# A decoder block on one core: the last product in two column halves, its square sums on VectorE, and two weight sums made earlier

**Profile.** One profiled execution on the slowest core, in us unless ns is written; L12 is line 12 of the kernel. 1 busy time (PEld: TensorE's weight loads), 2 busy tenths in 40 slices (PEclk: granted clock), 3 DMA queues, 4 the chain that ended last, 5 costly groups with the idle time before them and its releaser, 6 DMA issues.

```text
span 780.2 us, 9927 instructions
## 1 busy us (share of the span) xinstructions
PE 766.6 (98%) x3640; PEld 641.7 (82%) x3640; DVE 527.1 (68%) x881; ACT 365.1 (47%) x609; POOL 62.7 (8%) x115
## 2 busy tenths in 40 slices
PE   7999999999999999999999999999999999999995
PEld 6888888888888888888888998888888788878874
DVE  5723667787776336885635769845895579758897
ACT  4522656665656734232325545544443344334533
POOL 2000000122323003000001200000000000000004
PEclk9999999999999999999999999999999999999998
DMA  8333232221222631426331453136003720162005
GB/s 296 103 115 107 60 103 68 68 81 56 83 79 82 189 106 57 119 71 243 108 108 55 162 183 115 51 128 227 27 1 89 255 88 1 55 219 105 0 1 108
DMA packets 92156, 81.34 MB, mean 104 GB/s; under 512 B 2896, under 2 KB 77648, under 8 KB 92112
## 3 DMA queue, kind: packets, MB, share of 16 engines
q1 hardware_dynamic: 90864, 79.70, 31.7%
q0 software_dynamic: 576, 1.05, 1.0%
q10 hardware_dynamic: 672, 0.01, 0.0%
HBM read 77.60 MB, written 3.15 MB: 103 GB/s over the span
## 4 chain that ended last, share of the span: by engine, by line
PE 96%; DVE 1%; DMA 1%; ACT 0%; DVEq 0%; issue 0%; POOL 0%; SPq 0%; ACTq 0%; POOLq 0%
PE acc L1414 28%; PE acc L1416 28%; PE acc L1415 28%; PE aux L1415 2%; PE aux L1416 2%; PE aux L1414 2%; PE aux L1527 1%; PE aux L1526 1%; DMA g_pre<-in_norm_mix_pre 1%; PE aux L1536 1%; PE aux L1601 1%; PE acc L1555 1%; PE acc L1552 1%; PE aux L1509 1%; PE aux L1456 1%; DVE x L974 0%
## 5 line engine op out<-in xcount | busy, mean ns | idle before, releaser
L1414 PE MATMUL acc<-actB_hi,w_hi 128*128 128x512 f32 (+1 forms) x544 | 207.2, 381 | 0.8 <-DVE sum L1357 0.8
L1416 PE MATMUL acc<-actB_hi,w_lo 128*128 128x512 f32 (+1 forms) x544 | 205.3, 377 | 0.0
L1415 PE MATMUL acc<-actB_lo,w_hi 128*128 128x512 f32 (+1 forms) x544 | 205.0, 377 | 0.0
L955 DVE TENSOR_TENSOR w_lo<-w_raw,w_hi 128x1024 fp32r<-128x1024 f32 x72 | 87.7, 1223 | 83.2 <-ACT w_hi L673 82.6
L1414 PEld LDWEIGHTS acc<-actB_hi,w_hi 128*128 128x128 f32 x544 | 102.4, 188 | 19.7 <-DVE w_lo L1233 1.6
L1416 PEld LDWEIGHTS acc<-actB_hi,w_lo 128*128 128x128 f32 x544 | 102.4, 188 | 19.0
L1415 PEld LDWEIGHTS acc<-actB_lo,w_hi 128*128 128x128 f32 x544 | 102.5, 188 | 18.1
L673 ACT ACTIVATE w_hi<-w_raw 128x1024 fp32r<-128x1024 f32 x72 | 75.5, 1052 | 71.1 <-PE acc L1416 68.8
L1414 PE MATMUL acc<-w_hi,actB_hi 128*128 128x512 f32 x160 | 62.7, 392 | 1.4 <-DVE actB_lo L965 1.3
L1416 PE MATMUL acc<-w_hi,op_lo 128*128 128x512 f32 x160 | 63.5, 397 | 0.0
L1415 PE MATMUL acc<-w_lo,op_hi 128*128 128x512 f32 x160 | 63.4, 396 | 0.0
(11 more groups left out here) (192 smaller groups left out, 1296.9 us busy)
## 6 DMA issues: line engine op xcount, KB each, us to landing
w_raw<-in_w_in SPq DMA_DIRECT2D x44, 512.0 KB, 3.8
w_raw<-in_w_ff_in SPq DMA_DIRECT2D x32, 512.0 KB, 4.1
down_raw<-in_w_ff_out SPq DMA_DIRECT2D x16, 1024.0 KB, 6.7
w_raw<-in_w_b SPq DMA_DIRECT2D x8, 512.0 KB, 3.6
w_raw<-in_w_a SPq DMA_DIRECT2D x8, 512.0 KB, 3.7
w_raw<-in_w_o SPq DMA_DIRECT2D x8, 512.0 KB, 3.9
x<-in_x SPq DMA_DIRECT2D x4, 512.0 KB, 7.7
x<-in_x SPq DMA_DIRECT2D x1, 2048.0 KB, 8.6
```

Of the source, the lines that this page charges most:

```text
L955: nc.vector.tensor_tensor(w_lo[:, j], w_raw[:, j], w_hi[:, j].bitcast(F32), ALU.subtract).then_inc(lo_made, 1)
L1414: nc.tensor.matmul(o, a_hi, b_hi, start=first, stop=False)
L1415: nc.tensor.matmul(o, a_hi, b_lo, start=False, stop=False)
L1416: return nc.tensor.matmul(o, a_lo, b_hi, start=False, stop=last)
```

**Timings so far.**

- median of 3 runs: 781.8 us (780.94 to 783.09)
- the profiled execution: 781.92 us, its span 780.2 us
- TensorE matmuls, busy: 766.6 us (98% of the span)
- VectorE, busy: 527.1 us (68%)
- ScalarE, busy: 365.1 us (47%)
- GpSimd, busy: 62.7 us (8%)
- granted TensorE clock, mean: 0.997
- chain that ended last, share of TensorE: 96%

**Task.**

```python
def rms_norm(x, g):
    xf = x.astype(jnp.float32)
    y = xf * lax.rsqrt(jnp.mean(xf * xf, axis=-1, keepdims=True) + EPS)
    return (y * g.astype(jnp.float32)).astype(x.dtype)
...
    h = rms_norm(x, norm_mix_pre)
    proj = h @ w_in
...
    merged = jax.nn.sigmoid(gate_a) * (a @ w_a) + jax.nn.sigmoid(gate_b) * (att @ w_b)
    x = x + rms_norm(merged @ w_o, norm_mix_post)
    hf = rms_norm(x, norm_ff_pre)
    ff = jnp.square(jax.nn.relu(hf @ w_ff_in)) @ w_ff_out      # 1024 -> 4096 -> 1024
    return x + rms_norm(ff, norm_ff_post)
```

**Patch.** The last product (P2, part 1, of the last chunk) is computed as two halves of 256 columns, the left one into its old bank and the right one into bank 2 of `acc`; VectorE merges each half, and sums its squares itself with `tensor_tensor_reduce`, whose starting value is the sum so far (GpSimd's half with EPS for the left, the left's result for the right), so that GpSimd does only the power. The addition of `x1` for the left columns of tile 0 moves from behind the last merge to between the halves. ScalarE squares `sum6` before it rounds the last unit. In each chunk T3a and T3b follow T1a and T1b at tiles 2 and 4 (counted from 0; before at tile 6 and behind the first product's low part). In the chunks 1 and 2 the low part made during P2 comes after the first of its two merges. The low parts of the four sum operands move to a tensor of their own, `op_lo_sums`, in the lower region of SBUF, and `g_ff_post` moves to the upper.

```diff
-SUMS = ["T1a", "T1b", "T3a", "T2a", "T2b", "T3b", "T4a", "T4b"]
+SUMS = ["T1a", "T3a", "T1b", "T3b", "T2a", "T2b", "T4a", "T4b"]
...
-            op_hi, g_ff_post = group(a, [("op_hi", [P, PAIRS, 7, 2 * P], F32R), ("g_ff_post", [P, D], F32)])
+            op_hi, op_lo_sums = group(a, [("op_hi", [P, PAIRS, 7, 2 * P], F32R),
+                                          ("op_lo_sums", [P, PAIRS, 4, 2 * P], F32R)])
...
             def ff_half(tiles, squared):
                 pool.wait_ge(ff_squared, squared)
-                after(nc.gpsimd.tensor_scalar(ssq_eps[:, 1, tiles], ssq[:, 5, tiles], EPS, None, ALU.add))
+                nc.gpsimd.tensor_scalar(ssq_eps[:, 1, tiles], ssq[:, 5, tiles], EPS, None, ALU.add).then_inc(half_ready, 1)
...
             ff_half(slice(1, 2), 7)
-            ff_rstd(1, 8)
+            pool.wait_ge(last_squared, 2)
+            power(4, 1, rstd_ff)
...
+                    if c == CHUNKS - 1 and name == "P4":
+                        for p in range(2):
+                            ff_square(p, sum6[:, p], 1, 2 + p)
                     hi_ahead(product_item(c, name, 1))
                     if c == CHUNKS - 1 and name == "P3":
                         for p in range(2):
-                            ff_square(p, sum6[:, p], 1, 2 + p)
-                        for p in range(2):
                             ff_square(2 + p, sum4[:, p], 0, 2 + p)
-            for p in range(2):
-                ff_square(4 + 2 * p, sum1[:, p], 1, p)
-                ff_square(5 + 2 * p, sum2[:, p], 0, p)
+            ff_square(4, sum1[:, 0], 1, 0)
+            ff_square(5, sum2[:, 0], 0, 0)
+            ff_square(6, sum1[:, 1], 1, 1)
...
                         if n == 2:
                             weight_sum(c, "T1a")
+                            weight_sum(c, "T3a")
                         if n == 4:
                             weight_sum(c, "T1b")
-                        if n == 6:
-                            weight_sum(c, "T3a")
+                            weight_sum(c, "T3b")
...
-                    lo_ahead(item(c, at))
-                    for made in {8: ["T3b"], 10: ["T4b"]}.get(at, []):
-                        weight_sum(c, made)
+                    if name != "P2" or c == 0 or last:
+                        lo_ahead(item(c, at))
+                    if at == 10:
+                        weight_sum(c, "T4b")
                     if 0 < c and not last and name in ROTATING:
                         dst = {"P1": sum1, "P6": sum6, "P4": sum4, "P2": sum2}[name]
                         for p in range(2):
                             bank_done(name, p)
                             nc.vector.tensor_tensor(dst[:, p], acc[:, p], dst[:, p], ALU.add).then_inc(taken, 1)
+                            if name == "P2" and p == 0:
+                                lo_ahead(item(c, at))
...
-            bank_done("P2", 1)
-            merge(sum2[:, 1], acc[:, 1], sum2[:, 1], signal=ff_ready)
+            for part, bank in ((0, 1), (1, 2)):
+                cols = slice(part * 2 * P, (part + 1) * 2 * P)
+                bank_done("P2", 1 if part else "left")
+                merge(sum2[:, 1, cols], acc[:, bank, cols], sum2[:, 1, cols], signal=ff_ready)
+                dve.wait_ge(ff_ready, 8 + part)
+                if part == 0:
+                    dve.wait_ge(half_ready, 3)
+                else:
+                    dve.wait_ge(last_squared, 1)
+                so_far = ssq[:, 4, 1:2] if part else ssq_eps[:, 1, 1:2]
+                total = var_eps[:, 4, 1:2] if part else ssq[:, 4, 1:2]
+                nc.vector.tensor_tensor_reduce(ff_act[:, 1, cols], sum2[:, 1, cols], sum2[:, 1, cols], 1.0 / D, so_far,
+                                               ALU.mult, ALU.add, total).then_inc(last_squared, 1)
+                if part == 0:
+                    add_x1(0, 0)
             gain(sum2[:, 1], 0, 1)
-            add_x1(0, 0)
             add_x1(1, 1)
             add_x1(1, 0)
...
+            def last_product(half):
+
+                cols = slice(half * 2 * P, (half + 1) * 2 * P)
+                bank = acc[:, 1, cols] if half == 0 else acc[:, 2, cols]
+                for j in range(PAIRS):
+                    r = product_item(CHUNKS - 1, "P2", j // 2)
+                    left, tokens = LEFT["P2"], slice(P, 2 * P)
+                    hi, lo = moving(w_hi, r % SLOTS)[:, j % 2, cols], moving(w_lo, r % SLOTS)[:, j % 2, cols]
+                    m = product(bank, (op_hi[:, j, left, tokens], op_lo[:, j, left, tokens]), (hi, lo),
+                                j == 0, j == PAIRS - 1)
+                return m
```

More of the change, by code:

```diff
@@ L175, in _pe_counts @@
         for c, name in LAST_TWO:
+            u = U_FF + product_item(c, name, 1)
+            if (p, name) == (1, "P2"):
+                n += 1
+                bank_done[u, "left"] = n
             n += 1
-            bank_done[U_FF + product_item(c, name, 1), p] = n
+            bank_done[u, p] = n
     return unit_done, bank_done
@@ L295, in hybrid_block @@
         with ExitStack() as a:
-            op_hi, g_ff_post = group(a, [("op_hi", [P, PAIRS, 7, 2 * P], F32R), ("g_ff_post", [P, D], F32)])
-        ctx.enter_context(nc.sbuf_tensor("region_a", [P, 2 * KT * S], F32))
+            op_hi, op_lo_sums = group(a, [("op_hi", [P, PAIRS, 7, 2 * P], F32R),
+                                          ("op_lo_sums", [P, PAIRS, 4, 2 * P], F32R)])
+        ctx.enter_context(nc.sbuf_tensor("region_a", [P, PAIRS * 11 * 2 * P], F32))
         w_raw = keep("w_raw", [P, SLOTS, UNIT])
@@ L353, in hybrid_block @@
                     ("junk_wo", [P, D], F32), ("g_mix_post", [P, D], F32), ("g_ff_pre", [P, D], F32)])
-            sum1, sum6, sum4, sum2, s_raw, ff_act, op_lo, down_raw = group(a, [
+            sum1, sum6, sum4, sum2, s_raw, ff_act, op_lo, g_ff_post, down_raw = group(a, [
                 ("sum1", [P, 2, COL], F32), ("sum6", [P, 2, COL], F32), ("sum4", [P, 2, COL], F32),
                 ("sum2", [P, 2, COL], F32), ("s_raw", [P, 4, 2 * P], F32), ("ff_act", [P, 4, S], F32),
-                ("op_lo", [P, PAIRS, 7, 2 * P], F32R), ("down_raw", [P, PAIRS, 2, D], F32)])
+                ("op_lo", [P, PAIRS, 3, 2 * P], F32R), ("g_ff_post", [P, D], F32), ("down_raw", [P, PAIRS, 2, D], F32)])
         with ExitStack() as a:
-            _, mix = group(a, [("pad3", [P, 22528], F32), ("mix", [P, TT, D], F32)])
-        ctx.enter_context(nc.sbuf_tensor("region_b", [P, 26624], F32))
+            _, mix = group(a, [("pad3", [P, 19456], F32), ("mix", [P, TT, D], F32)])
+        ctx.enter_context(nc.sbuf_tensor("region_b", [P, 23552], F32))
         acc = ctx.enter_context(nc.psum_tensor("acc", [P, 4, COL], F32))
@@ L414, in hybrid_block @@
         ff_ready, ff_squared, gained, y_made = sem("ff_ready"), sem("ff_squared"), sem("gained"), sem("y_made")
+        half_ready, last_squared = sem("half_ready"), sem("last_squared")
         scaled, x1_stored, added = sem("scaled"), sem("x1_stored"), sem("added")
@@ L651, in _ @@
             ff_half(slice(2, 4), 2)
+            pool.wait_ge(half_ready, 1)
             ff_rstd(2, 3)
@@ L657, in _ @@
             ff_half(slice(0, 1), 5)
+            pool.wait_ge(half_ready, 2)
             ff_rstd(0, 6)
@@ L1250, in weight_sum @@
                     dve.wait_ge(down_loaded[2 * h + 1], 16 * (c + 1))
-                if name[:2] in ("T2", "T4"):
-                    made = {"T2": "T1", "T4": "T2"}[name[:2]] + name[2]
+                if name[:2] in ("T2", "T3", "T4"):
+                    made = {"T2": "T1", "T3": "T1", "T4": "T2"}[name[:2]] + name[2]
                     dve.wait_ge(t_made, c * len(SUMS) + SUMS.index(made) + 1)
@@ L1315, in _ @@
                         dve.wait_ge(s_made, count + 4)
-                        nc.vector.tensor_tensor(op_lo[:, j, 3:7].rearrange("p a s -> p (a s)"),
+                        nc.vector.tensor_tensor(op_lo_sums[:, j].rearrange("p a s -> p (a s)"),
                                                 s_raw[:].rearrange("p a s -> p (a s)"),
@@ L1333, in gain @@
                     cols = slice(half * COL, (half + 1) * COL)
-                    dve.wait_ge(ff_ready, {(1, 0): 5, (0, 0): 6, (1, 1): 7, (0, 1): 8}[half, t])
+                    dve.wait_ge(ff_ready, {(1, 0): 5, (0, 0): 6, (1, 1): 7, (0, 1): 9}[half, t])
                     nc.vector.tensor_tensor(down_raw[:, t, 0, cols], src, g_ff_post[:, cols],
@@ L1667, in item_product @@
                     j = 2 * h + jj
-                    at = (slice(None), j, LEFT[name], slice(p * P, (p + 1) * P))
+                    left, tokens = LEFT[name], slice(p * P, (p + 1) * P)
+                    a_lo = op_lo[:, j, left, tokens] if left < 3 else op_lo_sums[:, j, left - 3, tokens]
                     hi, lo = moving(w_hi, r % SLOTS)[:, jj], moving(w_lo, r % SLOTS)[:, jj]
-                    m = product(BANKS[name][:, p], (op_hi[at], op_lo[at]), (hi, lo),
+                    m = product(BANKS[name][:, p], (op_hi[:, j, left, tokens], a_lo), (hi, lo),
```

(8 more changed lines are left out.)

**After the run.** Change in run time: -0.4%.

The kernel after takes 778.05 us (median of 8 runs, 777.53 to 780.13) against 781.49 us (8 runs): a ratio of 0.996 with an interval of 0.995 to 0.9971, faster by 3.4 us or 0.4%.

What follows compares the result with a forecast made beforehand. TensorE, busy for 98% of the span, was taken to bound the kernel. The terms -0.8 us at the boundaries and +0.2 in the tail summed to -0.6 us, "no change" by the 0.3% bound: 781.2 us, range 779.7 to 782.5.

Steps and rivals of the forecast that it cites:

- Where the low parts lie costs no time: Low parts of the four sum operands, moved to SBUF's lower region: the move was forecast to change the time by nothing.
- -0.8 us at the boundaries: Chunk boundaries: VectorE takes the first bank before making the low part ahead, so two TensorE waits of 0.4 us go.
- I expect nothing from the earlier weight sums: T3's 1.22 us passes move to tiles 2 and 4, where TensorE runs four units ahead of the splits: no gain.
- the feared wait of 0.7 us in each of four chunks: Slower case, chance 0.05: extra passes at tiles 2 and 4 delay VectorE's low parts, TensorE waits, kernel about 784.5 us.
- +0.2 us in the tail: Behind the last matmul, VectorE works nearly alone: +0.3 us, or about +0.1 if earlier squares pull GpSimd forward.
- The range and the chances: Whole kernel: 779.7 to 782.5 us; chances of faster 0.08, same 0.87, slower 0.05.

**Why the prediction was wrong.**

The prediction was "no change" at 781.2 us; the kernel became faster by 3.4 us, from 781.49 to 778.05. The main causes are two. TensorE's products became shorter because four low parts lie elsewhere in SBUF and VectorE no longer holds these products up: with these low parts moved and the two weight sums made earlier, the stretch from the feed-forward's start to the last matmul was 2.03 us shorter. And two holes in TensorE's row (places where its matmuls follow each other more slowly), at the ends of the chunks 1 and 2 counted from 0, closed: with VectorE's order changed there and nothing else, that stretch was 1.30 us shorter. Together this is 3.33 us; in the kernel after, where the halves of the last product cost 0.2 us, it is 3.10. The rebuilt tail (the last product in halves and its square sums on VectorE) gave nothing in the median. The prediction had ruled out the first cause and mis-sized the second.

- **"Where the low parts lie costs no time" failed, and it is the largest single term.** The prediction put it at nothing without a reason. The products that read their stationary low part from the upper region of SBUF step 0.2313 us a matmul, those that read it from the lower 0.2267 (by the declared sizes, more than 156 KB up a partition and some 92 KB up). That is 0.11 us for each product of 24 matmuls, 1.76 us for the 16 products whose low parts were moved. With the place of these low parts changed and nothing else, these products were shorter by that much. With the two groups of low parts exchanged in the kernel after, the slow steps went over to the others: a product of the moved group went back from 5.44 to 5.54 us, and one of the other group came down from 5.55 to 5.44. The profile before shows the difference nowhere as a wait or as idle time; it could have been seen by comparing steps from start to start, since the products that make the hidden tiles, whose operands all lie in the lower region, step 0.2267 us there already. Why the upper region is slower was not tried. The Trainium skill (TensorE: Matmul & The Clock Gate, Back-to-back issue gap) says that the spacing of matmuls in a stream is set by the weight load and the matmul together; the traces agree so far as a change of the stationary operand's place alone changes the step.
- **"-0.8 us at the boundaries" was the right mechanism, mis-sized.** VectorE made a low part ahead of the merge that frees TensorE's bank. The two holes cost 0.63 us each; with only the merge moved ahead of the low part, 1.30 us were saved. The sum took the wait from the list of the matmuls, 0.39 us each; that list leaves out the 0.17 us in which the row before the hole runs to its end, and the slow step behind it (0.31 for 0.23). The weight loads' list gives 0.80 us for each of these holes.
- **"I expect nothing from the earlier weight sums" was nearly right by itself and wrong in the whole.** Its reason has the order turned round: it lets TensorE run ahead of the splits, while in the trace before ScalarE's rounding waited for TensorE to free a slot, so that the splits run ahead. With the earlier sums alone 0.40 us was saved: in the last chunk VectorE made a sum ahead of the merges of the first product, which held TensorE by 0.36 us, and there was a hole of 0.19 us at the last product too, where its weight load waited for a low part. The list of the matmuls' waits shows neither. But the earlier sums are also what lets the shorter products count: moving the low parts alone saved 1.27 us up to the last matmul, the earlier sums alone 0.40, both together 2.03. Of the feared wait of 0.7 us in each of four chunks only a hole of 0.22 us in the first one came.
- **"+0.2 us in the tail" missed both of its sides, which nearly cancel; that the tail cost no time is luck.** The chain of engines grew by more than forecast: with the rebuilt tail alone the last additions started 0.7 us later behind the last matmul's start, and the halves cost another 0.24. The largest miss is GpSimd's power, 0.95 us instead of 0.57. It starts while VectorE multiplies by the gain, an instruction with two operands in SBUF. The traces repeat this: in the trace before, the power took 0.96 us where it started inside such an instruction at 765.72, and 1.43 to 1.58 at four places from 304 to 310 us, where the VectorE instruction was longer; in every such case of all eight traces it ended 0.41 to 0.43 us behind the end of that instruction. It took 0.55 to 0.57 us with VectorE idle, or in a merge that reads PSUM when it started. The Trainium skill (SBUF — State Buffer, Who interferes with whom) says that a VectorE instruction with two inputs in SBUF contends with a GpSimd instruction that reads SBUF; the traces agree. The square sum over 256 columns, 0.48 us as a row instead of 0.42, cost nothing: the next instruction starts 0.41 us behind its start.
- **The landing of the last stores was left out of the sum.** They took 3.86 us from the end of the last addition to the end of the span before and 2.45 after, or 2.73 with the rebuilt tail alone. This is what cancels the longer chain. From issue to landing the last store took 3.4 us before and 2.1 after. The Trainium skill (SBUF — State Buffer, The DMA setup-cost knee) puts a roughly fixed 2 us on every transfer; after, 2.1 us is close to that, before some 1.4 us more stood in the way. What stood there was not separated by a run: the second store of tile 0 leaves 3.3 us ahead of the end of the additions instead of 2.1, and the adding stores from GpSimd leave earlier too. The traces point to the adding stores: the last of them landed 1.37 us behind the end of the additions before and at their end after, and in all eight traces the last landing comes 1.9 to 2.4 us behind it. That they are the cause is argued, not shown. With the rebuilt tail alone the kernel took 782.13 us against 781.64, an interval that holds no change.
- **The range and the chances** rested on a sum of waits. A kernel that is "98% busy" left 4.0 us by the trace, of which the list of the matmuls' waits holds 0.8 us in this stage and the list of the weight loads' 2.5.

**What to carry to other kernels.**

Compare the step from start to start of matmuls of one shape across stages, not only busy shares and waits: a 2% longer step is busy time to the profile, and here it came from where the stationary operand lay in SBUF. Price a hole in TensorE's row by its steps (0.78 + 0.31 less twice 0.23), not by the wait that is listed (0.39), and look for holes in the waits of the weight loads too. And a part that shortens TensorE's work can run into the next engine's order, so that two parts together are worth more than alone (2.03 against 1.67 us here, from one trace each).

**What the runs showed of the hardware.**

- **The place of a stationary operand in SBUF changes the matmul's step.** Low parts of 128 x 128 in float32r cost 0.11 us more for 8 of 24 matmuls, some 14 ns each, in the upper region than in the lower. In P7 and P3 the excess falls on two steps: the one up to the matmul with that operand (0.2325 us on average against 0.2266) and the one behind it (0.2341 against 0.2266). By the declared sizes the fast place begins behind four tensors of 16 KB and one of 28, some 92 KB up a partition, and the slow one before behind 64 + 32 + 16 + 44 = 156 KB and the small tables. Where between them the step changes, and whether moving operands show it too, was not tried.
- **GpSimd's power on 128 x 1 waits out a VectorE instruction with two operands in SBUF in which it starts.** It takes 0.55 to 0.57 us otherwise, 0.95 or 0.96 when it starts inside one of 128 x 512 and 1.43 to 1.58 inside a longer one, and it then ends 0.41 to 0.43 us behind the end of that instruction. Where the VectorE product began 0.08 us behind the power's start (769.98 and 769.90 us in the trace before), the power took its 0.57 us.
- **The landing of the last stores is not one number**: at the same size of 256 KB a store it took 2.5 to 2.9 us from the end of the additions with the new tail and 3.5 to 4.1 us with the old one. In all eight traces the last landing came 1.9 to 2.4 us behind the landing of the last adding store from GpSimd; that this store is the cause is not shown.
